# A mixture-of-experts pass: the down projection moved into the three row-count arms, its rest rows run after the main rows without a branch

**Trace summary.** The page is one execution under the profiler, slowest core; times in us unless marked ns, Lnnn a source line. Parts: engine busy times, 40 slices in busy tenths (PEclk is TensorE's granted clock), DMA queues, the critical chain, the costliest instruction groups (busy, mean ns, idle before and its releaser), DMA issues.

```text
span 3006.5 us, 42801 instructions
## 1 busy us (share of the span) xinstructions
PE 2776.5 (92%) x15843; PEld 2255.4 (75%) x15844; DVE 1254.6 (42%) x2614; ACT 756.5 (25%) x1227; POOL 408.0 (14%) x463
## 2 busy tenths in 40 slices
PE   6988869999999999977999999999999999999970
PEld 4666657777644447757899999999999999999960
DVE  3133323332211112343365465563546556646337
ACT  2101022233300001211233243332323323423221
POOL 1545410000000000230011011111011111101000
PEclk9999978998999999968999999999999999999995
DMA  5201110000001103145698798896878889978627
GB/s 152 76 22 36 28 29 15 0 14 14 14 28 42 42 29 127 43 178 209 222 343 303 255 322 317 297 329 242 281 276 308 296 289 332 335 276 309 226 70 297
DMA packets 248217, 527.90 MB, mean 176 GB/s; under 512 B 29585, under 2 KB 61841, under 8 KB 248146
## 3 DMA queue, kind: packets, MB, share of 16 engines
q1 hardware_dynamic: 207888, 462.01, 43.4%
q0 software_dynamic: 21504, 55.37, 5.6%
q10 hardware_dynamic: 18754, 9.52, 1.4%
HBM read 492.60 MB, written 42.63 MB: 178 GB/s over the span
## 4 chain that ended last, share of the span: by engine, by line
PE 89%; DVE 3%; issue 3%; DMA 2%; ACT 1%; ACTq 1%; POOL 1%; SPq 0%; POOLq 0%; DVEq 0%
PE bank L1224 33%; PE bank L1904 11%; PE bank L1858 4%; PE bank L1254 4%; PE bank L1255 4%; PE bank L1256 4%; PE bank L1143 4%; PE bank L1763 3%; PE bank L1847 3%; PE bank L1727 2%; PE bank L1246 2%; PE bank L1781 2%; PE bank L1880 2%; PE bank L1247 2%; PE bank L1882 2%
## 5 line engine op out<-in xcount | busy, mean ns | idle before, releaser
L1224 PE MATMUL bank<-arena,ring 128*128 128x128 f32 (+2 forms) x4096 | 520.0, 289 | 13.4 <-issue 13.4
L1224 PEld LDWEIGHTS bank<-arena,ring 128*128 128x128 f32 x4096 | 518.4, 193 | 16.8 <-issue 14.4
L1224 PE MATMUL bank<-arena 128*128 128x128 f32 (+2 forms) x4096 | 512.7, 287 | 0.0
L1224 PEld LDWEIGHTS bank<-arena 128*128 128x128 f32 x4096 | 509.7, 191 | 0.0
L1029 DVE TENSOR_SCALAR arena<-bank,arena 128x192 f32<-128x192 f32 x512 | 189.3, 411 | 366.4 <-PE bank L1224 365.3
L1904 PE MATMUL bank<-arena,ring 128*128 128x512 f32 x768 | 331.7, 595 | 0.8 <-issue 0.8
L1015 DVE TENSOR_TENSOR lo_arena<-arena,w_hi 128x2048 fp32r<-128x2048 f32 x128 | 292.0, 2281 | 0.0
L1904 PEld LDWEIGHTS bank<-arena,ring 128*128 128x128 f32 x768 | 146.6, 191 | 185.5 <-issue 185.5
L861 ACT ACTIVATE w_hi<-arena 128x2048 fp32r<-128x2048 f32 x128 | 242.6, 1895 | 0.0
L806 POOL DMA_INDIRECT y_rows_dram<-arena x64 | 62.5, 976 | 1126.0 <-ACT arena L893 1019.1
L1254 PE MATMUL bank<-w_hi,act_hl 128*128 128x512 f32 x512 | 203.7, 398 | 0.0
(11 more groups left out here) (331 smaller groups left out, 3462.9 us busy)
## 6 DMA issues: line engine op xcount, KB each, us to landing
ring<-in_w_up_dram SPq DMA_DIRECT2D x128, 1024.0 KB, 6.9
arena<-in_w_up_dram SPq DMA_DIRECT2D x128, 1024.0 KB, 6.8
arena<-in_w_down_dram SPq DMA_DIRECT2D x128, 1024.0 KB, 5.1
arena<-y_rows_dram SPq DMA_DIRECT2D x8, 2048.0 KB, 17.0
ring<-in_w_in_dram SPq DMA_DIRECT2D x15, 1024.0 KB, 5.5
arena<-in_x_dram SPq DMA_DIRECT2D x16, 512.0 KB, 9.1
ring<-in_w_ssm_glu_dram SPq DMA_DIRECT2D x8, 512.0 KB, 4.2
ring<-in_w_attn_o_dram SPq DMA_DIRECT2D x4, 1024.0 KB, 5.3
```

The source lines that it names most:

```text
L1224: ins = pe.matmul(bank[u % 4][:, a * PASS:a * PASS + rows], up_chunk(2 * m + k // 4)[:, k % 4, f:f + P], x_T[:, k, 0:rows], start=(k == 0) ...
```

**Old kernel.**

| | before |
|---|---|
| time, median of 3 runs | 3003.25 us (3002.55 to 3008.27) |
| time of the profiled execution | 3008.27 us |
| span of its profile | 3006.5 us |
| TensorE matmuls busy | 2776.5 us, 92% of the span |
| VectorE busy | 1254.6 us, 42% |
| ScalarE busy | 756.5 us, 25% |
| GpSimd busy | 408.0 us, 14% |
| chain that ended last: TensorE | 89% |
| chain that ended last: "issue" | 3% |

**Reference program.**

```python
def clamped_swiglu(x_glu, x_lin):
    x_glu = jnp.minimum(x_glu, SWIGLU_LIMIT)
    x_lin = jnp.clip(x_lin, -SWIGLU_LIMIT, SWIGLU_LIMIT)
    return x_glu * jax.nn.sigmoid(SWIGLU_ALPHA * x_glu) * (x_lin + 1.0)

# in moe_ffn: the routed rows, grouped by expert
def expert_block(args):
    tok, e = args
    xb = h[tok]
    up = xb @ w_up[e] + b_up[e]
    act = clamped_swiglu(up[:, :D_FF], up[:, D_FF:])
    return act @ w_down[e] + b_down[e]
```

**Change tried.** The single down projection behind the three arms becomes one call in each arm. Whether the rest rows are run is now known when the code is built, so the branch in each of the four chunks is gone; the arms for 160 and 192 rows are nested in one branch on `n > P`. Within a chunk the rest rows' matmuls, which stood in a block ahead of the main rows, now follow the main rows of the same slice `kk`. No matmul is added or taken away, and `up` and `turn_x` are the same; `turn_x` is called inside `down`, so it too stands in the code three times per pass.

```diff
-            def down(p, n, ahead):
+            def down(p, rest, ahead):
 
                 for d in range(DN_CH):
                     if d == 1 and ahead:
@@
                     low = down_chunk(d, low=True)
-                    with (pe.If(n > P) if n is not None else nullcontext()):
-                        for kk in range(2):
-                            k = 2 * d + kk
-                            for c in range(2):
-                                cs = slice(c * 512, (c + 1) * 512)
-                                o = bank[6 + c][:, :]
-                                pe.matmul(o, act_hl[:, k, P:2 * P], w_hi[d][:, kk, cs], start=(k == 0), stop=False)
-                                pe.matmul(o, act_hl[:, k, P:2 * P], low[:, kk, cs], start=False, stop=(k == KT - 1))
                     for kk in range(2):
                         k = 2 * d + kk
                         first, last = k == 0, k == KT - 1
@@
                             pe.matmul(o, act_hl[:, k, 0:P], w_hi[d][:, kk, cs], start=first, stop=False)
                             pe.matmul(o, act_hl[:, k, 2 * P:3 * P], w_hi[d][:, kk, cs], start=False, stop=False)
                             ins = pe.matmul(o, act_hl[:, k, 0:P], low[:, kk, cs], start=False, stop=last)
+                        if rest:
+                            for c in range(2):
+                                cs = slice(c * 512, (c + 1) * 512)
+                                o = bank[6 + c][:, :]
+                                pe.matmul(o, act_hl[:, k, P:2 * P], w_hi[d][:, kk, cs], start=first, stop=False)
+                                ins = pe.matmul(o, act_hl[:, k, P:2 * P], low[:, kk, cs], start=False, stop=last)
                     ins.then_inc(pe_done, 1)
 
             def pe_pass(p, ahead):
@@
                 with pe.If(n < P + 1):
                     up(p, P)
+                    down(p, False, ahead)
                 with pe.If(n > P):
                     with pe.If(n < P + 33):
                         up(p, P + 32)
-                with pe.If(n > P + 32):
-                    up(p, PASS)
-                down(p, n, ahead)
+                        down(p, True, ahead)
+                    with pe.If(n > P + 32):
+                        up(p, PASS)
+                        down(p, True, ahead)
@@
                         turn_x(q + E_N)
                         up(q + E_N, PASS)
-                        down(q + E_N, None, False)
+                        down(q + E_N, True, False)
```

More of the change, by code:

```diff
@@ L23 @@
 import math
-from contextlib import ExitStack, nullcontext
+from contextlib import ExitStack
 import concourse.bass as bass
```

**Outcome.** Change in run time: +3.9%.

The changed kernel took 3122.43 us (median of four runs, 3118.41 to 3133.17), the kernel before 3005.76 us beside it: a ratio of 1.039 with a 95% interval of 1.0355 to 1.0424, so 3.9% slower.

What follows compares the result with a forecast made beforehand. The prediction took TensorE, busy throughout the expert loop at full granted clock, as the limit. It summed 3003.25 us + 0 for removed branches + 1 for one-time waits to about 3004 us, range 2998 to 3030.

Steps and rivals of the forecast that it cites:

- The step that failed: TensorE's expert loop: the longer loop body was expected to be kept close to the engine, as the one before.
- The rival: Expert loop: longer body no longer fits, 31 passes each wait 4.0 us, giving 3127 us; slower by over 0.2% had chance 0.23.
- The 1 us for longer one-time waits: Code fetch waits at the second and last pass: arms begin farther apart, 1 us more, uncertain by some 5 us.
- The removed branches: Expert loop: four branches per pass, 128 in all, hidden behind queued matmuls, so removing them gives 0 us.
- The order of the matmuls: Within a chunk: only order and control flow differ; number, shapes and waits of matmuls stay, with no term in the sum.

Runs made afterwards that it cites:

- 1918: The changed kernel with one copy of the rest down projection shared by the 160 and 192 row arms; 3081.54 us, ratio 1.025.

**Why the prediction was wrong.**

**The main cause.** The change lengthened TensorE's expert loop from 1782 to 2121 instructions in the compiled program, and a body of that length is fetched again while the loop runs. The kernel took 3122.43 us against 3005.76 us, 3.9% slower. Its queue of instructions carried 148 packets instead of 51, and in the loop's steady stretch of 1300 us 79 instead of none. Twelve passes in the loop and the last pass behind it, all those that follow a pass of 160 or 192 rows, began with a wait of 2.74 to 12.47 us; five instruction packets came around the one of 10.56 us. In all, the issue waits before the up projection rose by 90.7 us. That length is enough was shown with the kernel before and a never-run block behind its down projection: with 16 written matmuls in the block, a body of 1847 instructions, it took 3522.21 us. The same block at the end of a kernel with only two arms, a body of 1459, cost nothing (3079.82 us against 3077.90 us without it), so it is not the block's presence. And the arms do not cost by themselves: with two unbranched arms in a body of 1394 instructions no wait was left inside the loop, and the kernel took 3077.90 us beside 3009.31 us of the kernel before, about the estimated 82 us for passes that use a larger arm than they need, less 13 us of waits that were gone.

**The step that failed** was "I expect the longer one to be kept too". It argued from the whole program's 71 instruction packets that the loop of before is kept close to the engine. The first half is borne out (in the steady part of its loop it fetches none), and it says nothing about how much more would be kept. The prediction did not count the loop's instructions. The largest body that ran without fetching had 1782 of them, that of the kernel before, and one of 1847 already cost 17%. The kernel stood 65 instructions or less from the edge, and the change added 339. The count has to be the compiled one: the up projection has 128 matmuls per arm in the kernel's text and 256 per pass in the trace (8192 on its line in 32 passes).

The Trainium skill, page "Runtime: NRT & Kernel Launch", section "Instruction fetch mechanics", has the engine's instruction memory refilled in 16 KiB blocks of 256 instructions; the packets here are of that size (0.84 MB in 51). The same section gives TensorE 2048 instructions, and the change took the body from below that figure to above it. The runs put the edge somewhat lower for this loop: the body of 1782 ran without fetching, those of 1847 and 1918 did not, and the measurement decides.

The same section warns that a taken branch to code outside the fetched window of two pages has to wait for a fetch. The trace agrees for the passes that follow one of 160 or 192 rows, and not for those that follow a 128-row pass: these jump from the end of their arm over some 1450 instructions to the loop's end, and from there over 2121 back to its head, and show no wait and, from 2620 to 2740 us, no packet.

**The rival had the right mechanism, and its time was near by chance.** It said that the longer body no longer fits, and had 31 passes pay 4.00 us each, 124 us in all. Measured were 14 issue waits before the up projection, 104.1 us in all, against 3 with 13.4 us before: 90.7 us net, in 12 of the loop's passes and not in all. The rest was a term that no sentence of the prediction had: TensorE comes out of a 10.56 us wait at a granted clock of 0.50, and the same up projection matmuls took 25.0 us longer over the kernel. With some smaller terms this gives the 116.5 us between the two profiled spans. That the two sums nearly meet is chance.

**The 1 us for longer one-time waits came to nothing.** The waits of the second and the last pass went from 4.00 and 6.82 us to 8.02 and 2.74 us, 0.06 us less together. Both follow a pass with rest rows, so the second pass's wait cannot be told apart from the new ones.

**The removed branches were priced rightly, at nothing.** From one 128-row pass to the next it is 41.30 us with the four branches and 41.30 us in the two-arm kernel without them; a 192-row pass took 61.67 us with them and 61.70 us without. So there was nothing on the other side to pay for the added code.

**The order of the matmuls was rightly left out of the sum.** With the rest rows put back ahead of the main rows, and the arms kept, the kernel took 3124.24 us and fetched the same 148 packets.

**Still open** is which code is dropped, and what decides the price. Moving the loop of 1847 instructions by 131 took the time from 3522.21 us to 3290.58 us (one execution), and moving one of 1918 took it from 3081.54 to 3057.98 us. So the place has a share; how many blocks of 256 instructions a body may reach into was not tested. Nor did the runs settle why a 128-row pass in the changed kernel leaves the loop's head in place, while with a never-run block added to the loop of before no pass does.

**What to carry to other kernels.**

Before specialising code inside a hardware loop, count the compiled instructions of the loop body for that engine, never-executed arms included, and check against the trace how many a written matmul becomes (here four in the up projection, two in the down projection). Look in the trace whether the instruction queue is silent in the loop's steady part. If it is silent, the body fits, and each added copy risks losing that; in this kernel the removed branches were worth nothing against it. The waits of the changed kernel cost more than their length: beside 90.7 us more of waiting, the matmuls behind them took 25.0 us longer, and after the wait of 10.56 us TensorE came out at a granted clock of 0.50.

**What the runs showed of the hardware.**

TensorE ran a loop of 1782 instructions without a single instruction packet in 1300 us, so it was kept close to the engine. The edge lies close above, and its price is not proportional to what is added: 65 never-run instructions more in the body cost 17% (3522.21 us), while 339 with one arm of three run per pass cost 3.9% (3122.43 us). What a pass pays depends on which parts of a too long body it jumps between: with the down projection shared behind the arms and a long block behind it, a 128-row pass that followed another waited 9.8 us at its start and 11.3 us again between up and down, twice per pass.
